# The four turns of the recurrent input with the tokens stationary, their result turned by sixteen transfers and VectorE

### What is the reference?

```python
u, g = split(x @ rg_w_in)            # (256, 2048) each; the "recurrent input" u and the gate g
u = causal_depthwise_conv(u, width 4)
r, i = sigmoid(u @ block_diagonal gate weights + biases)
h = scan(a(r), i * u)                # linear recurrence over the 256 tokens
y = (h * gelu(g)) @ rg_w_out
```

### Which lines change?

The four turns of u keep the tokens stationary: a block of x is loaded as weights and 512 channels stream, 96 matmuls of 512 columns for a turn in place of 64 of 512 and 64 of 256. The result has tokens in partitions. ScalarE copies it to `sqr` in two halves; sixteen transfers of 32 partitions each (eight issued by SyncE, eight by ScalarE) move it within SBUF to `quad`; one VectorE transpose of 32x32 squares writes u with channels in partitions. The convolution's start waits for it (`psum_free`). The halves of the first two blocks of weights arrive and are split one by one, the first half ahead of x, and the transposes of the third pair of x move into the second block.

```diff
+        def part_moves(dst, src, of):
+            return [(dst[q * 32:(q + 1) * 32, i, :], src[i * 32:(i + 1) * 32, q, :])
+                    for i in of for q in range(GROUP)]
...
+            def move_u(t):                                   # SyncE
+                sp.wait_ge(u_evict, HALVES * (t + 1))
+                for dst, src in part_moves(quad, sqr, (0, 1)):
+                    sp.dma_start(dst, src).then_inc(u_moved, 16)
...
+            def first_token_turn(between):                   # TensorE
+                for kb in range(BLOCKS):
+                    if kb in between:
+                        between[kb]()
+                    pe.wait_ge(pair_ready, R_X + (kb + 1))
+                    if kb < 2:
+                        pe.wait_ge(first_lo[kb], 1)
+                    else:
+                        pe.wait_ge(wl_done, B_U + kb + 1)
+                    for c in range(kb * KCH, (kb + 1) * KCH):
+                        if c == 3:
+                            input_pair(2)
+                        if c in (1, 3):
+                            pe.wait_ge(wl_done, kb + 1)
+                        for part, low in ((0, 0), (1, 0), (0, 1)):
+                            for a in range(HALVES):
+                                mm = token_step(xin, 0, a, c, part, low)
...
-            turn(xin, 0, B_U, R_X, {**between, BLOCKS - 1: parameters}, halved=True)
+            first_token_turn({**between, BLOCKS - 1: parameters})
             pe.wait_ge(prm_ready, 1)
-            turn(xin, 1, B_U + BLOCKS, R_X)
-            pair(xin, B_U + 2 * BLOCKS, R_X, T_U + 2)
+            token_turn(xin, 1, B_U + BLOCKS, R_X)
+            for t in range(2, NG):
+                pe.wait_ge(psum_free, T_U + t - 1)
+                if t < U_TOK:
+                    token_turn(xin, 1 * (t % 2), B_U + t * BLOCKS, R_X)
...
-                    pe.wait_ge(psum_free, T_G + gt - 1)
+                    pe.wait_ge(u_evict, HALVES * (NG - 1 + gt))
...
             for k in range(BLOCKS):                          # ScalarE
+                if k == 0:
+                    split_half_hi(k, 0, first_half[k], first_hi[k])
                 act.wait_ge(xt_done, k + 1)
                 act.activation(xin[:, k * KCH:(k + 1) * KCH, 0, :], xt_bank(k), ACT.Copy).then_inc(xt_hi, 1)
...
+            def take_u(t):
+                act.wait_ge(mm_done, B_U + (t + 1) * BLOCKS)
+                ...
+                for a in range(HALVES):
+                    by_part = sqr.rearrange("p q (c a r) -> p a c q r", c=GROUP, a=HALVES)[:, a]
+                    by_col = banks(t % 2)[:, a, :].rearrange("p (c q r) -> p c q r", c=GROUP, q=GROUP)
+                    act.activation(by_part, by_col, ACT.Copy).then_inc(u_evict, 1)
+                act.wait_ge(u_evict, HALVES * (t + 1))
+                for dst, src in part_moves(quad, sqr, (2, 3)):
+                    act.dma_start(dst, src).then_inc(u_moved, 16)
...
-                take_hl(t % 2, b, u3[:, t * GROUP:(t + 1) * GROUP, :], hl_copied)
+                if t < U_TOK:
+                    take_u(t)
...
+            def turn_u(t):                                   # VectorE
+                dve.wait_ge(u_moved, MOVES * (t + 1))
+                dve.transpose(u3[:, t * GROUP:(t + 1) * GROUP, :].rearrange("p c (a i t) -> p i (c a) t", a=HALVES, t=32),
+                              quad.rearrange("p i (b r) -> p i b r", r=32)).then_inc(psum_free, 1)
...
             g = NG - 1
+            if U_TOK == NG:
+                turn_u(g)
             for k in range(1, CONV):
                 conv_step(g, k)
```

More of the change, by code:

```diff
@@ L67 @@
 SLAB_BLOCKS = 2 * NG * BLOCKS
+U_TOK = 4
 T_U, T_G, T_RO, T_MLP0, T_MO, T_MLP1 = 0, 4, 8, 12, 44, 48
@@ L82 @@
 HELD = BLOCKS - KCH
+MOVES = 16 * GROUP * GROUP
 W2_ORDER = [(t, kb) for lo, hi in ((0, HELD), (HELD, BLOCKS)) for t in range(2) for kb in range(lo, hi)]
@@ L148, in build_trunk @@
         stage_full = [sem(f"stage_full{s}") for s in range(STAGE)]
-        first_half = sem("first_half")
-        first_hi = sem("first_hi")
-        first_lo = sem("first_lo")
+        first_half = [sem(f"first_half{k}") for k in range(2)]
+        first_hi = [sem(f"first_hi{k}") for k in range(2)]
+        first_lo = [sem(f"first_lo{k}") for k in range(2)]
         x_loaded = [sem(f"x_loaded{k}") for k in range(BLOCKS)]
@@ L169, in build_trunk @@
         hl_copied = sem("hl_copied")
+        u_evict = sem("u_evict")
+        u_moved = sem("u_moved")
         conv_begun = sem("conv_begun")
@@ L265, in _ @@
                 sp.dma_start(res[:, :, pair], x_src[:, :, pair]).then_inc(x_loaded[kb], 16)
-                if kb > 1:
+                if kb == 1:
+                    sp.dma_start(wst[:, 1, COLS:2 * COLS], first[1, :, 1, :]).then_inc(stage_full[1], 16)
+                elif kb > 1:
                     load_block(first[kb], kb, None if kb < STAGE else kb)
@@ L277, in _, with u_before @@
                 sp.dma_start(dst, src).then_inc(prm_loaded, 16)
-            with sp.Fori(1, NG) as t:
-                load_turn(w_in, D + t * COLS, B_U + t * BLOCKS)
+            def move_u(t):
+                sp.wait_ge(u_evict, HALVES * (t + 1))
+                for dst, src in part_moves(quad, sqr, (0, 1)):
+                    sp.dma_start(dst, src).then_inc(u_moved, 16)
+            def u_before(t):
+                return {2: lambda: move_u(t)} if 0 <= t < U_TOK else {}
+            for t in range(1, NG):
+                load_turn(w_in, D + t * COLS, B_U + t * BLOCKS, u_before(t - 2))
             for gb in range(BLOCKS):
+                if gb in u_before(NG - 2):
+                    u_before(NG - 2)[gb]()
                 w = (rg_gate_a_w, rg_gate_x_w)[(gb // 2) % 2]
@@ L286, in _ @@
                   .then_inc(stage_full[gb % STAGE], 16)
-            with sp.Fori(0, NG) as t:
-                load_turn(w_in, t * COLS, B_G + t * BLOCKS)
+            for t in range(NG):
+                load_turn(w_in, t * COLS, B_G + t * BLOCKS, u_before(NG - 1) if t == 0 else {})
             load_turn(rg_w_out[0], 0, B_RO)
@@ L394, in _, with turn @@
             by_twos = [(n, low) for m in range(0, GROUP, 2) for low in range(2) for n in (m, m + 1)]
-            def turn(src, half, b, ready, between={}, halved=False):
+            def turn(src, half, b, ready):
                 dst = banks(half)
                 for kb in range(BLOCKS):
-                    if kb in between:
-                        between[kb]()
                     pe.wait_ge(pair_ready, ready + (kb + 1))
[L405 to L408, removed]
+                    pe.wait_ge(wl_done, b + kb + 1)
                     for c in range(kb * KCH, (kb + 1) * KCH):
-                        if halved and c == 1:
-                            pe.wait_ge(wl_done, 1)
                         s = c // KCH % SPLITS
@@ L419, in turn @@
                                 pe.matmul(dst[:, n, :], wh[:, s, w], src[:, c, :, :], start=(c == 0), stop=False)
+                    mm.then_inc(mm_done, 1)
+            def first_token_turn(between):
[15 more added lines that the diff above has]
+                                mm = token_step(xin, 0, a, c, part, low)
                     mm.then_inc(mm_done, 1)
@@ L496, in _ @@
             input_pair(1)
-            between = {k - 1: lambda k=k: input_pair(k) for k in range(2, BLOCKS)}
-            turn(xin, 0, B_U, R_X, {**between, BLOCKS - 1: parameters}, halved=True)
+            between = {k - 1: lambda k=k: input_pair(k) for k in range(3, BLOCKS)}
+            first_token_turn({**between, BLOCKS - 1: parameters})
             pe.wait_ge(prm_ready, 1)
-            turn(xin, 1, B_U + BLOCKS, R_X)
-            pair(xin, B_U + 2 * BLOCKS, R_X, T_U + 2)
+            token_turn(xin, 1, B_U + BLOCKS, R_X)
[3 more added lines that the diff above has]
+                    token_turn(xin, 1 * (t % 2), B_U + t * BLOCKS, R_X)
+                else:
+                    turn(xin, t % 2, B_U + t * BLOCKS, R_X)
             for gt in range(4):
@@ L768, in _, with split_half_hi @@
             first = cols_of(rg_w_in[0], D)
-            for q, landed in enumerate((first_half, stage_full[0])):
-                act.dma_start(wst[:, 0, q * COLS:(q + 1) * COLS], first[0, :, q, :]).then_inc(landed, 16)
-            act.dma_start(wst[:, 1, :].rearrange("p (k n) -> p k n", k=KCH), first[1]).then_inc(stage_full[1], 16)
+            for k, q, landed in ((0, 0, first_half[0]), (0, 1, stage_full[0]), (1, 0, first_half[1])):
+                act.dma_start(wst[:, k, q * COLS:(q + 1) * COLS], first[k, :, q, :]).then_inc(landed, 16)
             act.wait_ge(consts, 3)
             act.activation(eps[:, :], ones[:, 0:1], ACT.Copy, scale=LN_EPS * D).then_inc(eps_ready, 1)
+            def split_half_hi(k, q, landed, done):
+                act.wait_ge(landed, 16)
+                act.activation(wh[:, k, q * COLS:(q + 1) * COLS], wst[:, k, q * COLS:(q + 1) * COLS],
+                               ACT.Copy).then_inc(done, 1)
             for k in range(BLOCKS):
```

(61 more changed lines are left out.)

### What does the profiler show before the change?

How to read it: one execution, slowest core, us unless ns; L and a number is a source line. 1 busy time by engine, 2 the same in 40 slices (tenths; PEclk the granted TensorE clock), 3 DMA queues, 4 the chain that set the end, 5 groups by cost and what they waited for, 6 DMA issues and landing times.

```text
span 2095.0 us, 28820 instructions
## 1 busy us (share of the span) xinstructions
PE 2085.9 (100%) x9918; PEld 1749.5 (84%) x9918; DVE 1290.4 (62%) x1246; ACT 975.1 (47%) x1172; POOL 21.3 (1%) x16
## 2 busy tenths in 40 slices
PE   9999999999999999999999999999999999999999
PEld 8898888888888888888988888888888888888887
DVE  6869666665555565555766667675665554555565
ACT  5596455434444443443644445454434443443442
POOL 0000010000000000000000000010000000000000
PEclk9999999999999999999999999999999999999999
DMA  7665758766766766775654556658666766766763
GB/s 257 195 197 189 235 180 261 250 200 203 236 222 183 238 230 201 219 233 171 193 186 158 168 167 225 202 189 267 216 210 212 241 206 195 243 218 228 241 212 120
DMA packets 233547, 439.80 MB, mean 210 GB/s; under 512 B 15056, under 2 KB 37840, under 8 KB 232432
## 3 DMA queue, kind: packets, MB, share of 16 engines
q1 hardware_dynamic: 232032, 432.79, 65.2%
q10 hardware_dynamic: 1424, 5.77, 0.7%
HBM read 419.63 MB, written 18.87 MB: 209 GB/s over the span
## 4 chain that ended last, share of the span: by engine, by line
PE 99%; DMA 0%; ACT 0%; issue 0%; DVE 0%; ACTq 0%
PE ps L427 75%; PE ps L419 11%; PE ps L416 5%; PE ps L726 1%; PE ps L725 1%; PE ps L724 1%; PE ps L558 1%; PE ps L739 0%; DMA wst<-in_rg_w_in_dram 0%; PE ps L524 0%; PE ps L523 0%; PE ps L525 0%; PE ps L596 0%; PE ps L714 0%; PE ps L599 0%; PE ps L575 0%
## 5 line engine op out<-in xcount | busy, mean ns | idle before, releaser
L1014 DVE TENSOR_TENSOR wl<-wst,wh 128x1024 fp32r<-128x1024 f32 x743 | 887.8, 1219 | 327.3 <-ACT wh L757 324.0
L757 ACT ACTIVATE wh<-wst 128x1024 fp32r<-128x1024 f32 x743 | 769.8, 1059 | 649.1 <-PE ps L427 411.8
L427 PE MATMUL ps<-wh,hid 128*128 128x512 f32 x2560 | 695.9, 390 | 0.0
L427 PEld LDWEIGHTS ps<-wh,hid 128*128 128x128 f32 x2560 | 479.5, 188 | 98.9
L427 PE MATMUL ps<-wh,xin 128*128 128x512 f32 x2048 | 548.9, 389 | 0.0
L427 PEld LDWEIGHTS ps<-wh,xin 128*128 128x128 f32 x2048 | 383.9, 188 | 79.4
L427 PE MATMUL ps<-wl,hid 128*128 128x512 f32 x1280 | 404.6, 389 | 0.0
L419 PE MATMUL ps<-xin,wh 128*128 128x512 f32 x960 | 331.2, 395 | 0.8 <-DVE wl L1014 0.8
L427 PE MATMUL ps<-wl,xin 128*128 128x512 f32 x1024 | 315.2, 389 | 0.0
L427 PEld LDWEIGHTS ps<-wl,hid 128*128 128x128 f32 x1280 | 240.2, 188 | 50.0
L416 PE MATMUL ps<-xin,wl 128*128 128x256 f32 x960 | 256.8, 278 | 0.0
(11 more groups left out here) (138 smaller groups left out, 835.9 us busy)
## 6 DMA issues: line engine op xcount, KB each, us to landing
wst<-in_mlp_w_dram SPq DMA_DIRECT2D x512, 512.0 KB, 4.7
wst<-in_moba_w_qkv_dram SPq DMA_DIRECT2D x96, 512.0 KB, 4.6
wst<-in_rg_w_in_dram SPq DMA_DIRECT2D x62, 512.0 KB, 4.1
wst<-in_rg_w_out_dram SPq DMA_DIRECT2D x32, 512.0 KB, 4.9
sq_by_quad<-f SPq DMA_DIRECT2D x128, 128.0 KB, 2.5
f<-sq_by_quad SPq DMA_DIRECT2D x32, 512.0 KB, 5.1
wst<-in_moba_w_out_dram SPq DMA_DIRECT2D x32, 512.0 KB, 5.3
f<-in_x_dram SPq DMA_DIRECT2D x8, 256.0 KB, 6.3
```

Source lines behind the costliest of these rows:

```text
L427: return pe.matmul(banks(half)[:, a, :], src[:, c, part, a * P:(a + 1) * P], (wl if low else wh)[:, s, w], start=(c == 0 and part + low == 0),
L757: act.activation(wh[:, off % SPLITS, :], wst[:, slot, :], ACT.Copy).then_inc(wh_done, 1)
L1014: dve.tensor_tensor(wl[:, off % SPLITS, :], wst[:, off % STAGE, :], wh[:, off % SPLITS, :], ALU.subtract).then_inc(wl_done, 1)
```

### How long did it take before?

| | before |
|---|---|
| median of three runs | 2097.36 us |
| profiled execution, its own time | 2096.86 us |
| its span | 2095.0 us |
| PE busy | 2085.9 us (100%) |
| DVE busy / ACT busy | 1290.4 us (62%) / 975.1 us (47%) |
| granted TensorE clock, mean | 1.00 |
| chain that ended last | PE 99% |
| first turn of u | begins at 7.71 us, ends at 34.38 us |
| second turn of u | 34.38 to 56.97 us |

### What did the forecast say?

The prediction took TensorE as the bound, 99% of the chain of waits. Savings of 2.4 us in the turns against a 4.9 us stop after the last gave +2.5 us, so 2099.9 us, range 2096.8 to 2103.5.

### Faster or slower?

The kernel now needs 1.3% more time.

The change made the kernel slower: 2124.36 us, median of four runs (2123.97 to 2127.30), against 2097.28 us of the kernel before, median of four; the ratio is 1.0131, 95% interval 1.0119 to 1.0144. Everything lies before the turns of g: their first matmul starts at 151.41 us in place of 124.24 us, 27.2 us later. (These times are starts in the timeline; the chain of waits puts the same matmuls of the kernel before 0.16 us later, 34.38 and 124.40 us.)

A forecast was written before the change was run, and what follows sets the result against it.

The forecast's parts named there:

- is hidden after three turns, as their convolutions have a whole turn to spare: Turns one to three of u: the added copies, issues, landing and transpose were to cost nothing, unlike after the last turn.
- a stop of 4.5 to 5 us at the third gate product: After the last turn of u: TensorE stands still about 4.5 to 5 us for late sigmoids; nothing later gives it back.
- From the turn's end to the start of the convolution: After the last turn of u: about 8.5 us in place of 3.1, 5.4 us later, through copies, issues, landing and transpose.
- The price of an issue: Behind the last turn's copies: eight issues on each queue at 0.43 us each, 3.4 us.
- the 2.5 us to the last landing: Behind the last turn's issues: about 2.5 us until the last transfer lands, the page's median for such stores, before a 1.25 us transpose.
- a longer stop might cost granted clock: TensorE's clock after a longer stop: a possible further cost, which no row shows; given no size.
- 21.77 us for a turn with tokens stationary: Turns of u: 96 matmuls at the MLP's 0.2267 us each take 21.77 us, against 22.20 us with weights stationary.
- 1.6 were forecast: Turns two to four of u: the token-stationary matmuls save 0.8 + 0.4 + 0.4 = 1.6 us.
- The first turn was to save 0.8 us: First turn of u: same pace and a shrunken 0.78 us second-block wait, partly returning at the third, save about 0.8 us.

### Why was the prediction wrong?

The forecast was 2099.9 us (2096.8 to 2103.5); measured were 2124.36 us, against 2097.28 us before the change. Its direction was right and its size was ten times too small: +2.5 us against +27.

**The main cause.** ScalarE and VectorE work through each turn in a fixed order, each waiting for the other. ScalarE copies the result out; each makes its part of the next blocks of weights (a "split"); ScalarE starts the convolution, VectorE does its steps, ScalarE makes the high part, and the next copy follows. A round of this, from one copy to the next, has to fit into a turn. Before, it did: while ScalarE was late a round took 18.2 and 20.6 us, against 22.2 us for a turn, and at the last two copies it waited 0.17 and 0.83 us for TensorE. The change lengthened the round to 26.5 us, against 21.8 us of matmuls in a turn. ScalarE was 6.3 us late at the first copy, as before, and copied the last turn out 12.2 us after its end (120.43 against 108.26 us). Two things did it.

First, the transfers: eight of the sixteen are issued by ScalarE behind its copy, 5.1 us a turn. With these left out the kernel took 2112.8 us, and with the wait for the landing gone as well 2108.2 us, 16.1 us less than the change; without that wait alone it took 2123.3 us. So the issues are the larger part, and the landing counts only once they are gone, behind the last turn.

Second, the order that was to cover the transfers: ScalarE's start of the convolution stands two splits later and VectorE's transpose four splits later than the addition that it replaces. With no transfer at all and this order the kernel took 2108.2 us, with rounds of 22.5 to 23.9 us. With the order of before put back and the tokens still stationary it took 2097.3 us, 10.9 us less, with rounds of 18.0 to 21.6 us, and is not distinguishable from the kernel before (ratio 0.9996, 0.9986 to 1.0005). That run was on another chip; each taken against the kernel before on its own chip, the order is worth about 12 us.

The two shares are taken in this sequence. What the transfers would cost in the old order is not shown; eight issues after each copy that wait for nothing new, added to the kernel before, cost 3.0 us.

**The step that failed** is that what the change adds "is hidden after three turns, as their convolutions have a whole turn to spare". There was no turn to spare: the room in a round was 4.0 and then 1.6 us, and each round became 4.7 us longer than a turn's matmuls. The data may come late, but the engines that carry it have their time filled. The busy shares of 62% and 47% over the whole span do not say so; over the last three turns of u alone (34.2 to 101.2 us) VectorE was busy 82% and ScalarE 58%, and ScalarE stood another 4.2 to 5.3 us a round while VectorE did the convolution's steps.

**The last turn.** The prediction put a stop of 4.5 to 5 us at the third gate product, by sigmoids that come late. The stop is there and has that cause, but is 8.35 us; and in front of it is one of 7.37 us at the second gate product, for the copy out itself, which the prediction took to be on time. From the turn's end to the start of the convolution it reckoned 8.5 us, from the copy on it was 9.8 us (120.43 to 130.22), and the copy was late besides. Two terms of that sum were off. The price of an issue was taken as 0.43 us from the MLP's stores, 3.4 us for eight, where these, with SBUF on both sides, took 0.61 us each and 5.1 us for eight. And the 2.5 us to the last landing was not what the transpose waited for: without that wait the convolution started 9.8 us after the copy too. In its place stood one split of ScalarE and then one of VectorE, 2.2 us (126.70 to 128.94 us), which the prediction did not count.

The Trainium skill, "DMA: Bandwidth & Descriptors", section "Issuing engines are not separate DMA queues", says that the sequencer's time to start a transfer "is usually small relative to the DMA itself". The trace agrees for one transfer of 32 KB, 0.61 us beside 3.1 us from its issue to its landing (median); but eight in a row took 5.1 us of ScalarE, more than one of them needs to land. The same page of the Trainium skill, under "Rules for kernel authors", advises one transfer over all 128 partitions in place of two to separate halves of them; no run here shows what fewer transfers would bring.

**The clock.** The prediction said that a longer stop might cost granted clock and gave it nothing. It cost 6.5 us: after the stops of 7.37 and 8.35 us TensorE had 0.50 for about 4 us, after the one of 3.41 us it had a mean of 0.7 for 6 us, and after the one of 2.77 us it kept 1.00. The Trainium skill's "TensorE: Matmul & The Clock Gate", section "Part 1: The HAM clock gate (the "warmup" mystery)", names these two levels, 1.2 GHz idle and 2.4 GHz busy, and the windows agree.

**The gain.** 21.77 us for a turn with tokens stationary was right: with the order of before put back, the last three turns took 65.3 us (34.80 to 100.08 us), 1.7 us less than before, where 1.6 were forecast. The first turn was to save 0.8 us and lost 0.4 (34.66 against 34.22 us): the first weights came no sooner into use, as the second pair of x was transposed at 7.55 us in place of 7.09, and the wait that went at the second block came back as 1.16 us at the third, whose x is now transposed later.

### What carries over to other kernels?

Before work is given to an engine beside the bottleneck, look at how long a round of it takes while it is late, and compare that with the bottleneck's round: here 18.2 and 20.6 us against 22.2. The busy share does not say it; where two engines hand work to each other in a fixed order, a share of 58% can be nearly full. Eight transfers issued behind the engine's own result took 5.1 us of it, as much as five splits. And an order that lets others wait less, here splits moved in front of the chain that must be ready last, can cost much by itself: 10.9 us with no transfer left to cover. If a chain is late in one turn only a little, multiply by the turns: lag adds up until the bottleneck stands still.

### What did the runs show of the hardware that was not expected?

- An issue on ScalarE that waits for nothing recent runs while an activation is still executing: in the kernel before with eight such issues added after each copy, they began up to 3 us ahead of the copy in front of them (100.97 against 104.15 us), and the kernel lost only 3.0 us. The same number of issues behind a wait for the copy stood bare at 5.1 us.
- An issue of 32 partitions x 1 KB within SBUF took 0.61 us on ScalarE's queue and on SyncE's, more than the 0.43 us of a four times larger store to a tensor in HBM, and landed after 3.1 us where both queues issued eight, and after 2.4 us where only SyncE's did.
- After a stop of 3.41 us the granted clock fell, after one of 2.77 us it did not; but where the landing was not waited for, a stop of 2.79 us was followed by a mean of 0.68 over the next 3 us, and with ScalarE's issues left out as well, one of 2.67 us by 0.50 from 126 to 128 us. So the length of a stop alone does not tell, here, whether the clock falls.
